# Tokens that enter and leave as features by tokens, the first norm over three blocks in place, and first products by halves of the features

### What is the reference?

```python
# 1152 tokens (1024 of a prompt, 8 samples of 16) of 1024 features, f32, 2 layers
def rmsnorm(x, g):
    return x * lax.rsqrt(jnp.mean(x * x, axis=-1, keepdims=True) + EPS) * g

def hybrid_layer(x, c, ...):
    mod = jax.nn.silu(c) @ w_mod + b_mod                  # w_mod: 1024 x 3072
    shift, scale, gate = jnp.split(mod, 3, axis=-1)
    h = rmsnorm(x, norm_g) * (1.0 + scale[:, None]) + shift[:, None]
    z = h @ w_in                                          # 1024 x 2752
    ...                    # convolution, latent attention, window attention, all from z
    out = jnp.concatenate([out_conv, out_mla, out_swa], axis=-1) @ w_out
    return x + gate[:, None] * out, states

for i in range(2): x, states = hybrid_layer(x, c, ...)
y = rmsnorm(x, final_norm_g)
```

### What was edited?

The host lays out the tokens, `c` and the output as features by tokens, and the final gain as one column per feature tile. Tokens load straight into `x` in three blocks. The squares of a block are added up on VectorE, summed and spread by TensorE, and `x` is scaled, modulated and split in place, for all three blocks and by halves of the features. The first products of layer 0 follow a new order, with the row of the second half among them. Layer 0 reads its residual from the input again; the scratch tensor only serves layer 1. The final norm works on `x` in place, six spreads by TensorE standing in for the transposes, and the last block's gain is put on by ScalarE. Loops of one trip over the layers are written out. The second weight pair now loads after both halves of the modulation weights, the first pair after a quarter of them.

```diff
-            xp = io["x_prompt"].rearrange("b (t p) d -> p (b t) d", p=P)
-            for i, (a, b) in enumerate(((0, 4), (4, 8))):
-                sp.dma_start(tok[:, a:b, :], xp[:, a:b, :]).then_inc(s_tok[i].sem, 16)
-            sp.dma_start(tok[:, ST, :], io["x_sample"].rearrange("b t d -> (b t) d")).then_inc(s_tok[2].sem, 16)
+            sp.dma_start(craw[:], io["cT"]).then_inc(s_c.sem, 16)
+            sp.dma_start(x[:, :, blk(0)], io["xT"][:, :, blk(0)]).then_inc(s_x[0].sem, 16)
+            sp.dma_start(masks_f[:], io["c_masks"]).then_inc(s_masks.sem, 16)
...
+            sp.dma_start(fin_g[:], io["final_norm_g"]).then_inc(s_fing.sem, 16)
+            for n in range(1, NBLK):
+                sp.dma_start(x[:, :, blk(n)], io["xT"][:, :, blk(n)]).then_inc(s_x[n].sem, 16)
             for half in range(2):
                 src = io["w_mod"][0].rearrange("(k p) n -> p k n", p=P)
...
                         sp.dma_start(modw[half][i][:, :, a, :], src[:, 4 * i:4 * i + 4, at_:at_ + 512])\
                             .then_inc(s_modw[half][i].sem, 16)
-                load_pair(0, half, half)
+                    if (half, i) in ((0, 0), (1, 1)):
+                        load_pair(0, half, half)
             sp.dma_start(tab[:], io["c_rope"][0]).then_inc(tab_in.sem, 16)
-
-            sp.wait_ge(s_xa.sem, TILES)
-            sp.wait_ge(s_xv.sem, TILES)
-            sp.dma_start(xT[:, :, 0:COLS_A], x[:, :, 0:COLS_A]).then_inc(x_out_a.sem, 16)
-            sp.dma_start(xT[:, :, COLS_A:], x[:, :, COLS_A:]).then_inc(x_out_b.sem, 16)
...
+                    sp.dma_start(x[:, 4 * i:4 * i + 4, :], (x_kept if L else io["xT"])[:, 4 * i:4 * i + 4, :]).then_inc(x_in[i].sem, 16)
...
-            def turn_y(t):
-
-                if t == 0:
-                    pe.wait_ge(z_dve.sem, z_dve.at(DEPTH - 1, NIN + NOUT))
-                for half in range(2):
-                    n = 2 * t + half
-                    if n >= 4:
-                        pe.wait_ge(s_yv.sem, n - 3)
-                    for k in range(4):
-                        mm = pe.transpose(psum[:, y_bank(t, half), tile(k)], x[:, 4 * half + k, tile(t)], ident[:])
-                    mm.then_inc(s_yT.sem, 1)
-
...
-            pe.wait_ge(s_const.sem, 32)
-            pe.wait_ge(s_cst.sem, 6)
-            bank = 0
-            for t in range(TILES):
-                pe.wait_ge(s_tok[min(t // 4, 2)].sem, 16)
-                for half in range(2):
-                    n = 2 * t + half
-                    if t >= 2:
-                        pe.wait_ge((s_xa, s_xv)[half].sem, t - 1)
-                    for k in range(4):
-                        mm = pe.transpose(psum[:, n % 4, tile(k)], tok[:, t, tile(4 * half + k)], ident[:])
-                    mm.then_inc(s_xT.sem, 1)
...
-            before = Lane(pe, -1)
-            pe.wait_ge(s_xa.sem, TILES)
-            pe.wait_ge(s_xv.sem, TILES)
-            strips = ident[:].rearrange("p (i c) -> p i c", c=32)[:, :, 0:1 + NB]
-            for half in range(2):
+            def first_sums(n):
+
+                pe.wait_ge(s_add.sem, n + 1)
+                for part in range(2):
+                    for i in range(3):
+                        mm = pe.matmul(psum[:, 0, 3 * n + i:3 * n + i + 1], sq_0[:, n, part, tile(i)], ones[:],
+                                       start=(part == i == 0), stop=(part == 1 and i == 2))
+                mm.then_inc(s_sum.sem, 1)
+
+            def first_spread(n):
+
+                pe.wait_ge(s_rstd.sem, n + 1)
+                for i in range(3):
+                    mm = pe.matmul(psum[:, 1 + n, tile(i)], rstd[:, 3 * n + i:3 * n + i + 1].broadcast_to([P, P]), ident[:],
+                                   start=True, stop=True)
+                mm.then_inc(s_bc.sem, 1)
+
+            def first_row(half):
+
...
                     if k % 4 == 0:
                         pe.wait_ge(s_modw[half][k // 4].sem, 32)
                     for i in range(4):
...
+                        mm = pe.matmul(psum[32 * i:32 * i + 32, 6 + half, 0:256], cT[:, k, :],
                                        modw[half][k // 4][:, k % 4, i // 2, 256 * (i % 2):256 * (i % 2) + 256],
                                        start=(k == 0), stop=(k == KD - 1))
                 mm.then_inc(s_row.sem, 1)
-                if half == 0:
...
+
+            def first_turn(half):
+
                 pe.wait_ge(s_rowc.sem, half + 1)
                 for j in range(2):
-                    mm = pe.matmul(psum[:, 4 + half, 4 * (1 + NB) * j:4 * (1 + NB) * (j + 1)].rearrange("p (i c) -> p i c", i=4),
+                    a = 2 * P + 4 * (1 + NB) * j
+                    mm = pe.matmul(psum[:, 7 - half, a:a + 4 * (1 + NB)].rearrange("p (i c) -> p i c", i=4),
                                    modrow0[:, half, tile(j)], strips, start=True, stop=True)
                 mm.then_inc(s_mod.sem, 1)
+
+            pe.wait_ge(s_const.sem, 16)
+            pe.wait_ge(s_cst.sem, 5)
+            strips = ident[:].rearrange("p (i c) -> p i c", c=32)[:, :, 0:1 + NB]
+            first_sums(0)
+            first_sums(1)
+            first_spread(0)
+            first_sums(2)
+            first_spread(1)
+            first_spread(2)
+            pe.wait_ge(s_cT.sem, 1)
+            first_row(0)
+            first_turn(0)
             pe.sem_inc(z_done.sem, 1)
 
...
+                def layer_0_in():
+
+                    for n in range(NBLK):
+                        pe.wait_ge(lo_h.sem, n + 1)
+                        for s in range(2):
+                            if n == 0:
+                                pe.wait_ge(lo_w.sem, lo_w.at(0, s - 1))
+                            if s == 0:
+                                products(0, [(n, n)], HALF_K[0])
+                            else:
+                                key_products(n, HALF_K[0])
+                            if n == s == 0:
+                                first_row(1)
+                            elif n == 0:
+                                first_turn(1)
+                    for n in range(NBLK):
+                        pe.wait_ge(lo_h.sem, NBLK + n + 1)
+                        mm = products(0, [(n, n)], HALF_K[1])
+                        if n == 2:
+                            mm.then_inc(z_done.sem, 1)
+                        if n:
+                            key_products(n - 1, HALF_K[1])
+                    key_products(2, HALF_K[1]).then_inc(z_done.sem, 1)
...
-                out_b(1, not last)
+                out_b(1, True)
                 for j in range(2, NOUT):
-                    if last and j <= 4:
-                        turn_y(2 * j - 4)
-                        turn_y(2 * j - 3)
-                    if last and j == 7:
-                        turn_y_end(range(5))
                     out_b(j)
-                if last:
-                    turn_y_end(range(5, NOUT))
...
+            x_spread(Lane(pe, DEPTH), 2, 3)
...
+            act.wait_ge(s_c.sem, 16)
+            act.activation(csil[:], craw[:], ACT.Tanh, scale=0.5).then_inc(s_cs.sem, 1)
+            for n in range(NBLK):
+                act.wait_ge(s_x[n].sem, 16)
+                for ks in (slice(0, 4), slice(4, 8)):
+                    act.activation(sq_0[:, n, ks], x[:, ks, blk(n)], ACT.Square).then_inc(s_sq.sem, 1)
...
-                scaled_wait(lane, n, half)
-                for k in range(4 * half, 4 * half + 4):
-                    ins = act.activation(h_hi[:, k, blk(n)], scaled[:, k, blk(n)], ACT.Identity, bias=mod[:, 0, k, 0:1])
-                lane.link(ins, hi_h)
+                cols = slice(n * BLK, min(n * BLK + BLK, SEQ))
+                ks = slice(4 * half, 4 * half + 4)
+                act.wait_ge(s_modc.sem, half + 1)
+                for k in (4 * half + 2, 4 * half + 3):
+                    ins = act.activation(x[:, k, cols], x[:, k, cols], ACT.Identity, bias=mod[:, 0, k, 0:1],
+                                         scale=amul[:, k, 0:1])
+                lane.link(ins)
+                act.wait_ge(s_h.sem, NBLK * half + n + 1)
+                lane.link(act.activation(h_hi[:, ks, blk(n)], x[:, ks, blk(n)], ACT.Copy), hi_h)
...
+            for half in range(2):
+                for n in range(NBLK):
+                    first_modulate(before, n, half)
...
+                def final_gain(*js):
+                    for j in js:
+                        squares_b(j)
+                        xk = x[:, ORDER_B[j], COLS_A:]
+                        lane.link(act.activation(xk, xk, ACT.Copy, scale=fin_g[:, ORDER_B[j]:ORDER_B[j] + 1]),
+                                  x_gained if j == NOUT - 1 else None)
...
+            def first_add(n):
+
+                dve.wait_ge(s_sq.sem, 2 * n + 2)
+                before.link(dve.tensor_tensor(sq_0[:, n, 0:4], sq_0[:, n, 0:4], sq_0[:, n, 4:8], ALU.add))
+                dve.tensor_tensor(sq_0[:, n, 0:2], sq_0[:, n, 0:2], sq_0[:, n, 2:4], ALU.add).then_inc(s_add.sem, 1)
+
+            def first_mean(n):
+
```

(216 more changed lines are left out.)

151 lines of the change are left out of this document (50 added, 101 removed).

### Where does the old version spend its time?

One profiled execution on the slowest core, in us unless ns is written; L12 is line 12 of the kernel. 1 busy time (PEld: TensorE's weight loads), 2 busy tenths in 40 slices (PEclk: granted clock), 3 DMA queues, 4 the chain that ended last, 5 costly groups with the idle time before them and its releaser, 6 DMA issues.

```text
span 1238.4 us, 18084 instructions
## 1 busy us (share of the span) xinstructions
PE 1193.8 (96%) x7348; PEld 1046.1 (84%) x7348; DVE 610.3 (49%) x1012; ACT 431.4 (35%) x783; POOL 64.5 (5%) x51
## 2 busy tenths in 40 slices
PE   4699999999999999999999999999999999999996
PEld 4499999999985666789999999999998566769996
DVE  3752332346437856663275233233644785656143
ACT  5452231222236433451175323122223554444010
POOL 1100001000000000002130000100000000000211
PEclk9799999999999999999999999999999999999998
DMA  9912111111122343365131211111112332116012
GB/s 347 367 34 73 34 34 50 35 40 60 53 91 90 133 145 111 112 230 178 46 99 49 72 34 45 39 36 59 40 63 82 113 109 78 43 34 238 1 66 88
DMA packets 72061, 112.95 MB, mean 91 GB/s; under 512 B 3617, under 2 KB 55977, under 8 KB 70706
## 3 DMA queue, kind: packets, MB, share of 16 engines
q1 hardware_dynamic: 71986, 111.92, 26.7%
HBM read 94.44 MB, written 16.42 MB: 90 GB/s over the span
## 4 chain that ended last, share of the span: by engine, by line
PE 89%; DVE 6%; ACT 1%; DMA 1%; SPq 1%; issue 0%; DVEq 0%; POOLq 0%; POOL 0%; ACTq 0%
PE psum L911 55%; PE psum L1246 6%; PE psum L1301 5%; PE psum L1280 3%; PE psum L1199 3%; PE psum L1189 1%; PE psum L902 1%; DMA modw<-in_w_mod 1%; PE psum L1315 1%; PE psum L1236 1%; DVE w_lo L1845 1%; DVE h_lo L1795 1%; PE psum L1297 1%; PE psum L1235 1%; PE psum L1085 1%; PE psum L1255 1%
## 5 line engine op out<-in xcount | busy, mean ns | idle before, releaser
L911 PE MATMUL psum<-h_hi,w_hi 128*128 128x384 f32 x1392 | 474.0, 340 | 5.1 <-DVE ckvT L1847 2.5
L911 PE MATMUL psum<-h_lo,w_hi 128*128 128x384 f32 x1392 | 466.6, 335 | 0.0
L911 PE MATMUL psum<-h_hi,w_lo 128*128 128x384 f32 x1392 | 466.5, 335 | 0.0
L911 PEld LDWEIGHTS psum<-h_hi,w_hi 128*128 128x128 f32 x1392 | 262.5, 189 | 10.6 <-issue 7.8
L911 PEld LDWEIGHTS psum<-h_hi,w_lo 128*128 128x128 f32 x1392 | 262.5, 189 | 0.5 <-issue 0.5
L911 PEld LDWEIGHTS psum<-h_lo,w_hi 128*128 128x128 f32 x1392 | 262.3, 188 | 0.0
L1845 DVE TENSOR_TENSOR w_lo<-raw,w_hi 128x1024 fp32r<-128x1024 f32 x61 | 77.3, 1267 | 205.0 <-ACT w_hi L1452 204.2
L1452 ACT ACTIVATE w_hi<-raw 128x1024 fp32r<-128x1024 f32 (+1 forms) x62 | 65.3, 1053 | 257.8 <-PE psum L911 179.8
L1301 PE MATMUL psum<-pT,ckv 128*128 128x512 f32 x144 | 73.9, 597 | 0.9 <-DVE pT L1848 0.4
L2024 DVE TENSOR_REDUCE smax<-psum 128x1 f32<-128x640 f32 (+7 forms) x72 | 55.1, 765 | 36.8 <-PE psum L1247 33.9
L1516 ACT ACTIVATE probs_p<-psum,nmax 128x128 f32<-128x128 f32 (+1 forms) x72 | 25.2, 362 | 121.1 <-DVE esink L1845 121.1
(11 more groups left out here) (227 smaller groups left out, 1454.9 us busy)
## 6 DMA issues: line engine op xcount, KB each, us to landing
raw<-in_w_in SPq DMA_DIRECT2D x18, 1024.0 KB, 5.4
raw<-in_w_mod SPq DMA_DIRECT2D x15, 1024.0 KB, 5.2
x<-xT_scratch SPq DMA_DIRECT2D x4, 2304.0 KB, 11.7
modw<-in_w_mod SPq DMA_DIRECT2D x8, 1024.0 KB, 15.0
raw<-in_w_out SPq DMA_DIRECT2D x10, 768.0 KB, 5.0
tab<-in_c_rope SPq DMA_DIRECT2D x6, 1152.0 KB, 6.4
tok<-in_x_prompt SPq DMA_DIRECT2D x2, 2048.0 KB, 9.9
ckvT_c<-in_cache_mla_ckvT SPq DMA_DIRECT2D x8, 512.0 KB, 3.7
```

Of the source, the lines that this page charges most:

```text
L911: mm = pe.matmul(psum[:, bank, 0:BLK], w_[:, k, :], h[:, k, blk(n)], start=(k == 0 and i == 0), stop=(k == KD - 1 and i == 2))
```

### What were the times without the change?

| | before |
|---|---|
| median of three runs | 1241.08 us (1240.74 to 1241.37) |
| profiled execution | 1240.27 us, span 1238.4 us |
| TensorE busy (PE) | 1193.8 us, 96% |
| VectorE busy (DVE) | 610.3 us, 49% |
| ScalarE busy (ACT) | 431.4 us, 35% |
| DMA | 112.95 MB, mean 91 GB/s |
| TensorE on the chain that ended last | 89% of the span |

### Faster or slower?

Run time stayed within half a per cent, down by 0.44%.

| | before | after |
|---|---|---|
| median | 1240.91 us (1238.53 to 1241.37, 6 runs) | 1235.09 us (1234.55 to 1235.56, 6 runs) |
| ratio, 95% interval | | 0.9956 (0.9943 to 0.9968) |
| span of the profiled execution | 1238.4 us | 1233.3 us |

A forecast was written before the change was run, and what follows sets the result against it. Bound by loads and a chain through all engines at the start, elsewhere by TensorE; 1241.1 - 10.7 (start) - 6.0 (end) = 1224.4 us, between 1217 and 1232.

The forecast's parts named there:

- The transposes at the end: Last stage: three steps with 16 transposes and fifteen more cost about 6.7 us of TensorE on the path; gain 6 us.
- The six spreads: Last stage: the spreads that replace the output's transposes cost 0.7 us.
- A last stretch that stays as long: Tail: gains a spread (0.5 us), keeps about 4 us of VectorE before the last, smaller stores; no change.
- Loads as the bound of the first row: Start: half 0's rows follow their weights at 31 to 34 us; first product at 40 to 41, some 8 us sooner.
- the 10 to 11 us that the start was to gain: Start: first stage ends near 71 us instead of near 81, passed on whole because TensorE is the bound after it.
- The work behind the first product: First stage: 120 products, second row and its turn take 10.3 + 15.5 + 4 us, ending near 71 with small waits.
- The risks that were named: Start: slow token loads and low clock together, against gains of 17 us, make about 1251 us; slower given chance 0.02.
- The tokens in runs of 1.5 KB: Start, risk: the tokens' 1.5 KB runs load at half the rate, 12 us later.
- The low clock: First stage, risk: the low clock covers all 120 products, 15 us more; forecast itself took double time for the first 30.

### Why was the prediction right about the end and wrong about the start?

**The measured outcome.** The kernel went from 1240.91 to 1235.09 us because 63 of the output's 72 transposes no longer lie between products of the last stage, where TensorE is the bound. With them put back as idle work the kernel took 1241.89 us, 6.8 us more. That is 1.0 us above the kernel before in one set of times and 2.7 in the other (1239.23 us); in the profiles it is 1.6 us of span (1240.0 against 1238.4), of which 1.3 is the step with the spreads that the new final norm needs. The start, rebuilt at much greater length, gave nothing: the next pair of weights begins at 82.29 us before and 82.46 us after.

**The transposes at the end: right.** The forecast took 1.7 us for each step with 16 transposes (5.91 less 4.23) and 6.7 us for all 63 that lie on the path; the steps went from 5.91 to 4.15 us, and the whole is 6.8. The six spreads were put at 0.7 us and cost 1.3 (a step of 5.51 us became one of 6.85): each f32 spread that the kernel writes is two matmuls in the trace, and the 12 keep TensorE for 1.26 us, without a wait in front of them.

```profile
1192.08 1.50 PE L813 MATMUL psum<-ident,rstd 128*128 128x128 f32 x12
1193.34 0.42 PE L888 MATMUL psum<-h_hi,w_hi 128*128 128x384 f32 x1
```

A last stretch that stays as long was right too: 11.5 us before, 11.4 after, with eight small stores and one more spread. The end was forecast at 6.0 us and gave 5.7.

**Loads as the bound of the first row: the step that failed.** The forecast had the modulation row of the first half follow its weights, at 31 to 34 us, and the first product at 40 to 41. It came at 52.67 us, 12 us later, and of the 10 to 11 us that the start was to gain none came. The weights were not what it waited for: the kernel with only this row moved ahead shows them landed at 30.7 us, and the changed kernel starts the row at 39.74, right behind the last of three spreads. The forecast put the norm that now stands ahead of it at nothing and never laid it out. That norm needs, for each block, squares (ScalarE), adding (VectorE), sums (TensorE), a mean (VectorE), a root (GpSimd), a spread (TensorE) and two scalings (VectorE), and all three blocks share queues that run in order. VectorE's part starts at 11.78 us and ends at 43.45, with 9.7 us of waiting for spreads in it.

**The cause, split by runs.** Each spread stood behind the sums of the next block. The root of block 1 was ready at 27.42 us, but its spread began at 33.55: the sums of block 2 stood ahead of it, and they need adds that VectorE does only after it has scaled block 0. With the spreads ahead of those sums, and nothing else changed, the first product came at 47.32 us and the kernel took 1229.69 us, 5.4 less. With the row also before the last spread, and block 2 scaled only after the first low part of block 0, the first product came at 44.69 us and the kernel took 1227.53 us. That is 8.0 of the 12 us. With the row alone moved ahead the kernel took 1236.83 us, 1.7 more, since the row's second half, waiting for its weights, then held up the sums of block 2 and the spread of block 1. The largest single cause of the missing gain is thus the order in which TensorE serves the norm of three blocks: 5.4 of 12 us. Another 2.6 us came with the row's place and the late scaling together, which no run parts. The other 4 us are in the main the row itself: in that last kernel it runs from 31.79 to 37.67 us, 3.7 us behind the 34 of the forecast, because it starts only after the sums of all blocks and takes 5.9 us in one piece. No run moved it further.

**TensorE's pace in that chain.** A part of the chain's length is not order but pace. The sums of a block took 2.7 us in the changed kernel, and 1.50 us for block 2 in the run with the row early, where TensorE came straight from the row; a spread took 1.63 us against 0.91 there. As an estimate from these rows, the faster pace would take 1.2 us off each block's sums and 0.7 us off each spread. No run changed the pace alone, so its share of the 12 us stays open.

**The work behind the first product: right in size.** The forecast gave 30 us for 120 products and the second row; the stage took 28.5 us (52.67 to 81.2), against some 32 before (48.81 to 81.0). That wins back most of the 3.9 us by which the first product comes later, which is why the start ends nearly even. TensorE in the two stretches (from:to, us, busy us, count, granted clock, DMA share, GB/s), the kernel before first:

```profile
48.81:81.00 32.19, 29.25 (x139) 0.79 0.36 137
```

```profile
52.67:81.20 28.53, 27.86 (x188) 0.91 0.00 1
```

It is idle for 0.7 us instead of 2.9, and 12 products instead of some 28 go at the slow spacing of 0.32 us, at a granted clock of 0.50 (an estimate of 2.4 us, at 0.32 less 0.17 us each). No run puts the old order of products back, so it is not shown how much of this the order by halves brings. What was taken off ahead of the first product came off the total: 5.35 became 5.4, 8.0 became 7.6.

**How the trace leads to the cause.** The Trainium skill, page "Perfetto Trace Analysis", section "Optimization Strategy", says to take the gaps of the engine in question in the stretch of interest, and to follow the semaphore that each one waits on. The trace agrees that this leads to the cause: the two gaps of 4.30 us on VectorE name TensorE's spreads, and the spread of block 0 starts 2.9 us after its root is ready, behind other work of its own engine.

**The risks that were named.** Neither came to what was feared. The tokens in runs of 1.5 KB, all landed by 17.4 us, loaded at 373 to 378 GB/s between 5 and 15 us, where the kernel before loaded at 414 to 415: a tenth slower, not half. The low clock covered only the first 12 of the 120 products, 0.32 us apart at a granted clock of 0.50 (52.6 to 56.8 us), the lower level of 1.2 GHz; before them TensorE had been idle for 5.79 us. The others ran 0.17 us apart at 1.00.

### What carries over to other kernels?

When a change moves a norm in front of the first product, lay out its chain engine by engine and block by block in program order before counting what the loads allow: an instruction is only as early as the slowest one ahead of it in its own queue. A stage that passes a value back and forth between engines wants the consumer step of block n issued ahead of the producer step of block n+1; here swapping two pairs of lines was worth 5.4 us, nearly as much as the whole change brought (5.8). Small work between the products of a bound engine counts in full (0.11 us per transpose). The 72 transposes of the tokens, which TensorE did from 9.85 to 20.08 us ahead of weights that landed at 21.84 and 28.54, brought no gain that shows when they went.

### What did the runs show of the hardware that was not expected?

Matmuls in f32 with hardly any columns are dear. The sums of one block are six written products of a single column, 12 matmuls in the trace, and took 2.69 to 2.72 us, 0.45 us each as written; a spread with 128 columns took 0.55 us per written product. The time goes to loading the 128 columns of the stationary operand: the 12 loads fill 2.63 of the 2.69 us.

The same sums took 1.50 us where TensorE had just come from the row of the modulation, with their 12 loads in 1.41 us:

```profile
14.65 2.63 PEld L823 LDWEIGHTS psum<-ones,sq 128*128 128x128 f32 x12 [14.65 <-issue]
```

```profile
34.19 1.41 PEld L823 LDWEIGHTS psum<-ones,sq 128*128 128x128 f32 x12 [0.73 <-issue]
```

The first is the changed kernel, 219 ns a load; the second the kernel with the row early, 117 ns a load. The profile gives a granted clock of 1.00, the level of 2.4 GHz, for both. But in the second kernel 6 such loads at 39.44 us, at a granted clock of 0.50, took 1.36 us, 227 ns each, which is the pace of the first. The kernel before shows the same: TensorE, idle until 9.81 us, did 20 transposes in the 4 us from 10 us on and 39 in the 4 us from 15 us on, both at a recorded 1.00. So in these traces the 1.00 recorded ahead of the first change of level does not tell the pace; the spacing of equal instructions does. The Trainium skill, page "TensorE: Matmul & The Clock Gate", section "LDWEIGHTS (loading the stationary operand)", has the load go by its columns over 1.2 per ns, which makes 107 ns for 128 as an estimate. The trace comes near it with 117 ns at the faster pace; at the slower one a load takes twice as long.

GpSimd's first reciprocal root took 2.22 us, the same instruction on the next blocks 0.86 and 0.85 us; in the kernel before, the first root, on 6 columns instead of 3, took 1.33 us. Why the first is longer is not shown, and spans on GpSimd are rough. With the spreads ahead of the next sums, the spread of block 0 starts right behind that root (20.07 us), so a forecast from the later roots would leave out 1.4 us there.
